# A weight-streaming encoder: the first weight block in three pieces, block 1 on GpSimd, another order of the first loads

## The diff under test

Block 0 is loaded in three pieces of 2, 2 and 4 chunks of 128 input features: pieces 0 and 1 on ScalarE's queue with the norm weights (64 columns of the parameters) between them, piece 2 on SyncE's queue behind the first two pieces of x. The other 432 parameter columns, and block 1, move in front of most of request 1's x. ScalarE rounds pieces 0 and 1, GpSimd rounds piece 2 and the whole of block 1 (in halves for its low part); VectorE makes the low part of piece 0, GpSimd those of the others. TensorE begins with four float32 matmuls of the constant ones into a bank that nothing reads at that time, and waits per piece. The counts of `w_hi` and `w_lo` start at block 2 (`FIRST`). Elsewhere waits are renumbered for this, and some semaphores of later loads are merged (the two constant tables of the first layer, the three tables of the GLA layer, the last stores), without moving any other work.

```diff
@@ -44,6 +44,8 @@
     BLOCKS += [(_n, _u // len(_k), sum(_k[:_u % len(_k)]), _k[_u % len(_k)]) for _u in range(_c)]
 TOTAL = _at
 SLOTS, MORE_SLOTS = 4, 6
+PIECES, FIRST = ((0, 2), (2, 4), (4, 8)), 2
+HALVES = ((0, 4), (4, 8))
 SLOT_AT = FF * T * 2 + 640
 WIDE = [(BASE["hout"] + 4, BASE["gin"] + 9), (BASE["gout"] + 3, TOTAL)]
...
@@ -79,6 +81,7 @@
 PAIRS = KD // 2
 TURN = {0: 2, 1: 3, 2: 2, 3: 4}
 GROUPED = {2: 4}
+WARM = 4
 
 
 PCOLS = {}
...
@@ -315,7 +318,7 @@
         def lo(eng, engine, f):
 
             s, n = SLOT[f], BLOCKS[f][3] * P
-            eng.wait_ge(w_hi, f + 1)
+            eng.wait_ge(w_hi, f + 1 - FIRST)
             engine.tensor_tensor(wlo[s][:, 0:n], raw[s][:, 0:n], whi[s][:, 0:n].bitcast(F32),
                                  ALU.subtract).then_inc(w_lo, 1)
...
@@ -343,7 +346,7 @@
 
             kts = BLOCKS[f][3] if kts is None else kts
             if wait:
-                pe.wait_ge(w_lo, f + 1)
+                pe.wait_ge(w_lo, f + 1 - FIRST)
             for k in range(kts):
                 if by_chunk is not None:
                     pe.wait_ge(sem(by_chunk[0]), by_chunk[1] + k0 + k + 1)
...
@@ -671,38 +674,90 @@
 
 
 
+        def piece(t, q, of=PIECES):
+
+            return t[:, of[q][0] * P:of[q][1] * P]
+
+        def load_piece(eng, q):
+
+            eng.dma_start(piece(raw[0], q), piece(w_stream["hin"][0], q)).then_inc(
+                sem(f"w0_in{q}") if q else raw_in[0], 16)
+
+        def load_x(sp, i):
+
+            r, c = i // PAIRS, 2 * (i % PAIRS)
+            at = (r * KD + c) * SEQ
+            sp.dma_start(ckr(xres, c, r, 2), x_in[:, at:at + 2 * SEQ].rearrange("p (c s) -> p c s", s=SEQ)).then_inc(
+                sem(f"x_in{i}"), 16)
+
         def act_start(act):
-            hi(act, 0)
+            def high(r, c):
+                if c % 2 == 0:
+                    act.wait_ge(sem(f"x_in{r * PAIRS + c // 2}"), 16)
+                nc.scalar.activation(ckr(xw_hi, c, r)[:, 0], ckr(xres, c, r)[:, 0], ACT.Copy,
+                                     scale=prm("norm", x_norm(-1) + c)).then_inc(sem("res_hi"), 1)
+
+            def first_high(q):
+                act.wait_ge(sem(f"w0_in{q}") if q else raw_in[0], 16)
+                nc.scalar.activation(piece(whi[0], q), piece(raw[0], q), ACT.Copy).then_inc(sem("w0_hi"), 1)
+            first_high(0)
+            act.wait_ge(sem("norm_in"), 16)
+            high(0, 0)
+            high(0, 1)
+            first_high(1)
+            for c in range(2, KD):
+                high(0, c)
+            for c in range(KD):
+                high(1, c)
             act.wait_ge(sem("par_in"), 16)
-            for r in range(NREQ):
-                for c in range(KD):
-                    if c % 2 == 0:
-                        act.wait_ge(sem(f"x_in{r * PAIRS + c // 2}"), 16)
-                    nc.scalar.activation(ckr(xw_hi, c, r)[:, 0], ckr(xres, c, r)[:, 0], ACT.Copy,
-                                         scale=prm("norm", x_norm(-1) + c)).then_inc(sem("res_hi"), 1)
-            hi(act, 1)
             hi(act, 2)
             for r in range(NREQ):
                 act_res_squares(act, -1, r, zbuf)
 
         def pool_start(pool):
-            pool.wait_ge(w_lo, 2)
+            def low(f, q, of=PIECES):
+                nc.gpsimd.tensor_tensor(piece(wlo[f], q, of), piece(raw[f], q, of), piece(whi[f], q, of).bitcast(F32),
+                                        ALU.subtract).then_inc(sem("first_lo"), 1)
+            pool.wait_ge(sem("w0_hi"), 2)
+            low(0, 1)
+            pool.wait_ge(sem("w0_in2"), 16)
+            nc.gpsimd.tensor_copy(piece(whi[0], 2), piece(raw[0], 2)).then_inc(sem("first_hi"), 1)
+            pool.wait_ge(sem("first_hi"), 1)
+            low(0, 2)
+            pool.wait_ge(raw_in[1], 16)
+            nc.gpsimd.tensor_copy(whi[1][:], raw[1][:]).then_inc(sem("first_hi"), 1)
+            pool.wait_ge(sem("first_hi"), 2)
+            for h in range(2):
+                low(1, h, HALVES)
             lo(pool, nc.gpsimd, 2)
 
         def dve_start(dve):
-            lo(dve, nc.vector, 0)
+            dve.wait_ge(sem("w0_hi"), 1)
+            nc.vector.tensor_tensor(piece(wlo[0], 0), piece(raw[0], 0), piece(whi[0], 0).bitcast(F32),
+                                    ALU.subtract).then_inc(sem("dve_first"), 1)
             for r in range(NREQ):
                 for c in range(KD):
                     dve_res_low(dve, -1, r, c)
-            lo(dve, nc.vector, 1)
 
         def pe_start(pe, banks):
-            pe.wait_ge(sem("ones_set"), 1)
+            pe.wait_ge(sem("dve_first"), 1)
+            for _ in range(WARM):
+                nc.tensor.matmul(bank[7][:, 0:SEQ], ones[:, 0:P], ones[:], start=True, stop=True)
             for r in range(NREQ):
-                product(pe, 0, of_request(banks[0], r), xw_hi, xw_lo, r=r, wait=r == 0, last_of_block=r == 1,
-                        by_chunk=("res_lo", r * KD))
-            for j in (1, 2):
-                product(pe, j, banks[j][:], xw_hi, xw_lo)
+                for c in range(KD):
+                    if r == 0 and c == 0:
+                        pe.wait_ge(sem("dve_first"), 2)
+                    elif r == 0 and c in (2, 4):
+                        pe.wait_ge(sem("first_lo"), c // 2)
+                    pe.wait_ge(sem("res_lo"), r * KD + c + 1)
+                    first, last = three(0, of_request(banks[0], r), ckr(xw_hi, c, r)[:, 0], ckr(xw_lo, c, r)[:, 0], c,
+                                        c == 0, c == KD - 1)
+            last.then_inc(mm, 1)
+            for h in range(2):
+                pe.wait_ge(sem("first_lo"), h + 3)
+                product(pe, 1, banks[1][:], xw_hi, xw_lo, kts=KD // 2, k0=h * KD // 2, w0=h * KD // 2, start=h == 0,
+                        stop=h == 1, last_of_block=h == 1, wait=False)
+            product(pe, 2, banks[2][:], xw_hi, xw_lo)
 
 
         def dve_taps(dve, src, dst, w, n, of, center, taps, count):
...
@@ -2262,13 +2314,16 @@
 
         @block.sync
         def _(sp):
-            load(sp, 0)
-            for r in range(NREQ):
-                for i in range(PAIRS):
-                    at = (r * KD + 2 * i) * SEQ
-                    sp.dma_start(ckr(xres, 2 * i, r, 2), x_in[:, at:at + 2 * SEQ].rearrange(
-                        "p (c s) -> p c s", s=SEQ)).then_inc(sem(f"x_in{r * PAIRS + i}"), 16)
+            load_x(sp, 0)
+            load_x(sp, 1)
+            load_piece(sp, 2)
+            load_x(sp, 2)
+            load_x(sp, 3)
             load(sp, 1)
+            load_x(sp, 4)
+            sp.dma_start(par[:, 64:], params[:, 64:]).then_inc(sem("par_in"), 16)
+            for i in range(5, 8):
+                load_x(sp, i)
             load(sp, 2)
             sp.dma_start(ident[:], consts[:, 0:P]).then_inc(sem("ident_in"), 16)
             for f in range(3, TOTAL):
...
@@ -2285,15 +2340,16 @@
                         break
                     sp.wait_ge(sem("res_x"), of("res_x", 3) + r * PAIRS + i + 1)
                     sp.dma_start(ckr(out, 2 * i, r, 2), ckr(xres, 2 * i, r, 2)).then_inc(sem("out_stored"), 16)
-            sp.wait_ge(sem("out_stored"), (NREQ * PAIRS - 1) * 16)
-            sp.wait_ge(sem("last_stored"), 16)
+            sp.wait_ge(sem("out_stored"), NREQ * PAIRS * 16)
 
         @block.scalar
         def _(act):
-            act.dma_start(par[:], params).then_inc(sem("par_in"), 16)
+            load_piece(act, 0)
+            act.dma_start(par[:, 0:64], params[:, 0:64]).then_inc(sem("norm_in"), 16)
+            load_piece(act, 1)
             act_start(act)
             act.dma_start(cst[:], consts[:, P:NCONST]).then_inc(sem("cst_in"), 16)
-            act.dma_start(cosin[:], rope).then_inc(sem("rope_in"), 16)
+            act.dma_start(cosin[:], rope).then_inc(sem("cst_in"), 16)
             act_hin(act)
             act_ssd(act)
             act_mla(act)
...
@@ -2331,14 +2387,14 @@
             pool.wait_ge(sem("out_m"), of("out_m", 4))
             pool.wait_ge(sem("last_rstd"), 1)
             nc.gpsimd.tensor_tensor(m, m, rstd[:, 0:SEQ].unsqueeze(1).broadcast_to([P, 2, SEQ]), ALU.mult).then_inc(
-                sem("last_t"), 1)
-            pool.wait_ge(sem("last_t"), 1)
+                sem("last_x"), 1)
+            pool.wait_ge(sem("last_x"), 1)
             nc.gpsimd.tensor_tensor(x, x, m, ALU.add).then_inc(sem("last_x"), 1)
 
         @block.vector
         def _(dve):
-            nc.vector.memset(ones[:], 1.0).then_inc(sem("ones_set"), 1)
-            dve.wait_ge(sem("ones_set"), 1)
+            nc.vector.memset(ones[:], 1.0).then_inc(sem("dve_first"), 1)
+            dve.wait_ge(sem("dve_first"), 1)
             dve_start(dve)
             dve.wait_ge(sem("ident_in"), 16)
             dve_res_rstd(dve, -1, zbuf)
```

More of the change, by code:

```diff
@@ L463, in pe_group @@
                         if r == 0 and c == 0:
-                            pe.wait_ge(w_lo, base + j + 1)
+                            pe.wait_ge(w_lo, base + j + 1 - FIRST)
```

(29 more changed lines are left out.)

## The computation

```python
def trunk(x, p):
    for layer in range(DEPTH):
        h = rmsnorm(x, p['norm_w'][layer, 0])
        m = ssd_mla_mixer(h, ...) if layer % 2 == 0 else gla_mixer(h, ...)
        x = x + rmsnorm(m, p['norm_w'][layer, 1])
        h = rmsnorm(x, p['norm_w'][layer, 2])
        x = x + rmsnorm(conv_ffn(h, ...), p['norm_w'][layer, 3])
...
def ssd_mla_mixer(h, w_in, ...):
    proj = jnp.einsum('bsd,df->bsf', h, w_in)
```

## Where the time went without the edit

| | |
|---|---|
| time, median of three runs | 1344.21 us (1343.84 to 1345.17) |
| span of the profiled execution | 1342.2 us |
| TensorE matmul, weight load busy | 99%, 84% of the span |
| VectorE, ScalarE, GpSimd busy | 59%, 48%, 46% |
| chain that ended last, by engine | PE 93%, DVE 4%, ACT 1%, issue 1% |
| HBM traffic | 88 GB/s over the span, 205 GB/s in its first fortieth |

### Profiler output for the unedited kernel

How to read it: one execution, slowest core, us unless ns; L and a number is a source line. 1 busy time by engine, 2 the same in 40 slices (tenths; PEclk the granted TensorE clock), 3 DMA queues, 4 the chain that set the end, 5 groups by cost and what they waited for, 6 DMA issues and landing times.

```text
span 1342.2 us, 16578 instructions
## 1 busy us (share of the span) xinstructions
PE 1323.0 (99%) x6662; PEld 1121.4 (84%) x6662; DVE 786.8 (59%) x898; ACT 641.3 (48%) x1033; POOL 617.2 (46%) x294
## 2 busy tenths in 40 slices
PE   7999999999999999999999999999999999999997
PEld 6878878888898888888889888898998888888887
DVE  5856486830179988884002765276279988882002
ACT  6654777642355444443223575554554544443221
POOL 3344561255434544445553363553634554445551
PEclk9999999999999999999999999999999999999999
DMA  6232111123222333322333223301323233332321
GB/s 205 95 118 79 55 33 40 63 89 101 87 86 94 95 95 99 104 91 87 100 100 109 77 79 95 94 17 55 119 94 95 95 94 96 99 98 87 100 86 63
DMA packets 41454, 119.79 MB, mean 89 GB/s; under 512 B 4385, under 2 KB 12961, under 8 KB 41377
## 3 DMA queue, kind: packets, MB, share of 16 engines
q1 hardware_dynamic: 40160, 116.34, 27.6%
q10 hardware_dynamic: 1216, 2.38, 0.6%
HBM read 116.35 MB, written 2.23 MB: 88 GB/s over the span
## 4 chain that ended last, share of the span: by engine, by line
PE 93%; DVE 4%; ACT 1%; issue 1%; DMA 0%; ACTq 0%; DVEq 0%
PE bank L336 27%; PE bank L338 27%; PE bank L337 27%; PE bank L2041 1%; PE bank L2023 1%; PE bank L1506 1%; PE bank L1509 1%; PE bank L1325 1%; PE bank L387 1%; PE bank L1292 1%; PE bank L1536 1%; DVE sqacc L663 1%; DVE cbuf L711 1%; PE bank L1294 1%; DVE cbuf L715 0%
## 5 line engine op out<-in xcount | busy, mean ns | idle before, releaser
L319 POOL TENSOR_TENSOR wlo<-raw,whi 128x1024 fp32r<-128x1024 f32 (+2 forms) x215 | 526.5, 2462 | 640.3 <-ACT whi L313 640.2
L336 PE MATMUL bank<-xw_hi,whi 128*128 128x512 f32 (+1 forms) x1344 | 502.9, 374 | 8.3 <-DVE xw_lo L646 7.8
L338 PE MATMUL bank<-xw_hi,wlo 128*128 128x512 f32 (+1 forms) x1344 | 498.3, 371 | 0.0
L337 PE MATMUL bank<-xw_lo,whi 128*128 128x512 f32 (+1 forms) x1344 | 498.3, 371 | 0.0
L313 ACT ACTIVATE whi<-raw 128x1024 fp32r<-128x1024 f32 (+2 forms) x217 | 221.5, 1025 | 202.7 <-DMA raw<-in_fout 111.3
L336 PEld LDWEIGHTS bank<-xw_hi,whi 128*128 128x128 f32 x1344 | 254.0, 189 | 52.3 <-issue 8.6
L338 PEld LDWEIGHTS bank<-xw_hi,wlo 128*128 128x128 f32 x1344 | 253.9, 189 | 43.6
L337 PEld LDWEIGHTS bank<-xw_lo,whi 128*128 128x128 f32 x1344 | 254.1, 189 | 42.6 <-issue 0.2
L596 DVE RECIPROCAL small<-small 128x2 f32<-128x2 f32 x8 | 1.3, 165 | 315.1 <-ACT small L521 313.7
L715 DVE SCALAR_TENSOR_TENSOR cbuf<-ubuf,par,cbuf 128x510 f32<-128x510 f32 x100 | 168.7, 1687 | 3.5
L711 DVE SCALAR_TENSOR_TENSOR cbuf<-ubuf,par,cbuf 128x510 f32<-128x510 f32 x100 | 149.1, 1491 | 4.7 <-ACT cbuf L844 4.1
(11 more groups left out here) (274 smaller groups left out, 1359.8 us busy)
## 6 DMA issues: line engine op xcount, KB each, us to landing
raw<-in_fin SPq DMA_DIRECT2D x88, 512.0 KB, 3.5
raw<-in_fout SPq DMA_DIRECT2D x32, 448.0 KB, 3.2
raw<-in_gin SPq DMA_DIRECT2D x25, 512.0 KB, 3.6
raw<-in_hin SPq DMA_DIRECT2D x24, 512.0 KB, 3.6
raw<-in_hout SPq DMA_DIRECT2D x16, 512.0 KB, 3.6
raw<-in_fout SPq DMA_DIRECT2D x16, 512.0 KB, 3.5
raw<-in_gout SPq DMA_DIRECT2D x8, 512.0 KB, 3.7
xres<-in_x SPq DMA_DIRECT2D x8, 256.0 KB, 6.0
```

Source lines behind the costliest of these rows:

```text
L319: engine.tensor_tensor(wlo[s][:, 0:n], raw[s][:, 0:n], whi[s][:, 0:n].bitcast(F32), ALU.subtract).then_inc(w_lo, 1)
L336: first = nc.tensor.matmul(out_ap, wh, ah, start=start, stop=False)
L337: nc.tensor.matmul(out_ap, wh, al, start=False, stop=False)
L338: return first, nc.tensor.matmul(out_ap, wl, ah, start=False, stop=stop)
```

## Expected

TensorE, busy 99% of the span, bounds the kernel; at the start, full DMA delivers the last x near 12.6 us. High parts, low part and matmuls end block 0 near 14.0, not 15.17: gain 1.2, total 1342.9 us (1341.4 to 1344.1).

## Measured

The edit hardly moved the run time (+0.36%).

The changed kernel took 1349.12 us (1347.78 to 1350.28), the kernel before 1344.46 us beside it: a ratio of 1.0036, 95% interval 1.0026 to 1.0046. It is slower by 4.7 us. The ratio is of the fast runs alone; the six runs of the kernel before hold one of 7644.8 us, without which their median is 1344.37 us.

A forecast was written before the change was run, and what follows sets the result against it.

The forecast's parts named there:

- about 0.4: At the end of block 0, behind the last x: one low part, about 0.4 us, between two high parts and three matmuls.
- being late itself: At block 1: GpSimd is late with it; one of two strongest ways to slower, chance of slower 0.05.
- block 1 at the slow pace: TensorE's gaps slow 15 matmuls of block 1, 0.23 us more each, 3.4 us; total 1346.4 us, chance of slower 0.05.
- an end of block 0 near 14.0 us: On TensorE: block 0 ends near 14.0 instead of 15.17 us, a gain of 1.2 us, up to 1.6.
- 12.6 + 0.84 + 0.4 + 0.36: End of block 0: last x lands near 12.6 us, then two high parts of 0.42, a low part, three matmuls of 0.36.
- The early start: At the kernel's start: the first product begins near 4.8 us, inside TensorE's idle lead of 7.80 us.
- the products begin at the fast pace: At the first products: TensorE is already warm; before, 15 matmuls took 0.22 us each, later ones 0.11.
- most of an earlier start would turn into waiting: On TensorE in block 0: of the 3 us and the warm clock, most becomes waiting for x of request 1.
- the stream of loads was already full: DMA at the start: already full at 340 to 360 GB/s, with block 2 still last of the same 3.9 MB.

## Afterwards

### Why the prediction was wrong

The prediction was 1342.9 us, a gain of 1.2, within 1341.4 to 1344.1; measured were 1349.12 us against 1344.46, a loss of 4.7.

**The main cause: VectorE stands still while GpSimd reads SBUF, the on-chip memory both work from.** The change gave GpSimd the rounding of half of block 0 and all of block 1, and most of their low parts (what rounding leaves over), from 7.47 to 14.39 us, just when VectorE makes the low parts of x that each product waits for. One low part of x, 128x256, took 476 ns before and up to 2601 ns after, and fourteen of them took 12.14 us where sixteen had taken 6.42. The longest stood beside GpSimd's low part of block 2 (15.81 to 18.50 us), which GpSimd made before the change too, but then from 15.29 us on, when VectorE was done with x (13.60). So TensorE reached block 1 at 20.48 instead of 15.17 us. Four added GpSimd multiplications that no other engine needs, put beside those low parts in the kernel before, raised four of them to 1255 to 1262 ns and the time from 1344.47 to 1347.12 us (ratio 1.0025, 1.0015 to 1.0034). The changed kernel with GpSimd's share of blocks 0 and 1 on ScalarE and VectorE instead had all low parts of x back at 480 to 486 ns and took 1345.05 us against 1344.38 of the kernel before (1.0005, 0.9995 to 1.0014): some 4.1 of the 4.7 us were gone.

The Trainium skill has this in "SBUF — State Buffer", section "Who interferes with whom": a VectorE instruction with two SBUF inputs contends with a GpSimd instruction that reads SBUF, not with one that only writes it; the ports they contend for are an exclusive lock, and the order of issue decides who blocks. The traces agree: low parts grew beside GpSimd's subtractions and casts, while beside its two clearings of tiles, which only write (0.52 us each, from 18.44 us on), the low parts that began from 18.70 us on took 472 to 473 ns.

**The step that failed: the low part was priced at "about 0.4" us, from a stretch where GpSimd was idle.** The prediction added up what stands behind the last load of x: two high parts on ScalarE, a low part on VectorE, three matmuls on TensorE. It took VectorE's price from a window of the kernel before in which GpSimd's busy time is 0.00, and put nothing for GpSimd's work at the same time; in the changed kernel seven of the low parts took 0.67 to 2.60 us. GpSimd was named as a risk only for being late itself, and it was not: its low parts of block 1 were done at 14.39 us, ahead of need. The other way to slower that was named, block 1 at the slow pace, did not come either: its matmuls of 512 columns followed each other by 0.23 us. The forecast was of an end of block 0 near 14.0 us (its own terms, 12.6 + 0.84 + 0.4 + 0.36, give 14.2). The last piece of x landed near 13.2 us instead of 12.6 (issued at 6.4, 6.8 us to landing), and ScalarE's last high part was done at 14.30. By the low part's old price of 0.48 us and three matmuls of 0.36 the end would have been about 15.1; the other 5.3 us are, by this estimate, the stall.

**The early start was smaller than forecast.** The first product was put near 4.8 us and came at 6.89. The first piece of the weights, a quarter of the block (128 KB instead of 512), was in use at 4.81 us, hardly sooner than the whole block (4.87) had been; in the other four traces it was 4.58 and 4.77 us for the piece, 5.10 and 5.35 for the whole block. The norm weights held ScalarE until 5.72.

**TensorE was not warm in the changed kernel's trace.** The prediction let the products begin at the fast pace. The four matmuls on ones ran from 1.19 to 4.97 us, and after 1.92 us of idle time the real ones began 0.21 us apart, the pace of 1.2 GHz, as before at their start. The trace's record of the granted clock begins only at 17.59 us, with the full clock, and there the spacing falls from 0.21 to 0.12 us. In two runs of close relatives (GpSimd's low part of block 2 made to wait for VectorE; GpSimd out of the split of blocks 0 and 1) that record begins at 4.58 and 4.76 us, in the last of the matmuls on ones, and the first six products ran 0.12 us apart; in the next gap of about 0.8 us the clock fell to half (7.99 and 8.18 us) and the pace was 0.21 again. In the changed kernel the slow pace cost nothing in the end, since TensorE waited for VectorE even so (0.80 us of idle time ahead of 18.84 us). With GpSimd's low part of block 2 held back it did cost: VectorE was done 2.2 us sooner, TensorE only 0.94 us, as the granted clock over 8.55 to 17.80 us was 0.50.

**What held:** that most of an earlier start would turn into waiting. Even without the stall the rest of the change won nothing that can be measured (1345.05 against 1344.38 us, with the split on ScalarE and VectorE), and with only block 1's load put ahead of request 1's x the time did not move either (1345.11 us; 1.0007, 0.9998 to 1.0017). That the stream of loads was already full was right as well: 382 GB/s against 359, and block 2 was taken up at 14.68 instead of 14.08 us. But it was VectorE, not the loads, that set the end of block 0.

**What stays open:** block 1 starts 5.3 us later, the total is 4.7 us longer. The difference is won back near 750 us: matmuls that sum squares there start 5.35 us later at first (730.27 against 724.92 us), those of the next norm only 4.68 us (761.30 against 756.62), where the kernel before has TensorE wait 0.32 us for VectorE's reduce. Why was not tried. Why the full clock was granted ahead of the first product in two traces and not in the changed kernel's was not tried either. And in those two traces the clock fell to half once more, behind a pause of TensorE (2.0 and 1.7 us) near 200 us, and some 1.6 us were lost there: with GpSimd out of the split, for instance, the sums of the first norm were 1.03 us later than in the kernel before, the next ones, near 360 us, 2.65. The changed kernel's trace has the same pause (1.7 us) and no such fall. Its timed runs do differ: three at a mean granted clock of 0.993 took 1349.55 to 1350.28 us, the other three (0.994 to 0.998) 1347.78 to 1348.70. So a part of the 4.7 us, perhaps 1 us, may hang on the clock and not on the stall; no run tests that.

### What to carry to other kernels

Before work is moved to GpSimd, list VectorE's instructions with two SBUF inputs at that time: each can grow by as much as one GpSimd instruction, so an engine that is idle on the page isn't free. Price an instruction from a stretch where the same neighbours run, and look at the spread of one line and shape: least 475 and greatest 2601 ns is a stall, not work. An earlier start pays only if the whole chain behind it moves, here the last load of x, not the first: ScalarE was done with x at 14.30 us after the change and at 12.72 before.

### What the runs showed of the hardware

The stall was in the profile before already, away from the start: VectorE's convolution taps in the kernel before take 749 ns at least, 751 in the median and 2779 at most, all of one shape. The longest began at 453.94 us, beside GpSimd subtractions (two from 453.19 us on, 5.78 us); the thirteen with no GpSimd instruction beside them took 749 to 752 ns.

```profile
L715 DVE SCALAR_TENSOR_TENSOR cbuf<-ubuf,par,cbuf x100: 749/751/2779, 51.3 to 1216.0; 128x510 f32<-128x510 f32 x100
```

A GpSimd instruction with one input, a cast, holds VectorE up as one with two does: the low parts that began in the casts of 0.81 and 1.23 us took 0.83 and 1.25 us. And whole instructions alternate: beside four multiplications of 1.22 us VectorE's low parts took 1.26 us, one for one, and the four took 1.21 to 1.22 us throughout.

The granted clock has to be read with the spacing of the matmuls. Matmuls of 256 columns followed each other by 0.21 us where it shows 0.50 (8.55 to 17.80 us, with GpSimd's low part of block 2 held back), but also where it shows 1.00: in the changed kernel (7.83 to 14.39 us) and in the kernel before (7.80 to 11.10). In these two the record of the clock begins later, at 17.59 and 11.31 us, with the full clock and just where the spacing falls to 0.12 us; the 1.00 shown ahead of that is no reading.
